# Swapping the order of score and output matmuls in a two-deep attention pipeline

## The edit

In the loop of TensorE, iteration v emitted turn(v + 1), score(v + 3), output(v); it now emits score(v + 2), turn(v + 1), output(v). Seen along the stream of instructions, score(v + 3) now stands behind output(v), in front of turn(v + 2), where it stood in front of output(v). At the opening of the SWA attention VectorE now does the rotary of query tile 8 (`queries(0)`) before the maxima of the second unit, and the scaling of tile 9 (`queries(1)`) before it copies the first unit's transposes; ScalarE adds the bias of tile 9 (`last_query(0)`) before its own copy of them.

```diff
@@ -827,10 +827,10 @@   (ScalarE)
                 for v in range(v0, last):
                     if v + 1 < last:
                         exps(v + 1)
+                    if last_query and v == v0:
+                        last_query(0)
                     if swa or v > v0:
                         evac(v)
-                    if last_query and v == v0:
-                        last_query(0)
                     if v > v0:
                         copy_weight(v - 1)
                     if last_query and v == v0 + 1:
@@ -1482,11 +1482,11 @@   (VectorE)
                 last = v0 + len(units)
                 maxima(v0)
                 if swa:
+                    queries(0)
                     maxima(v0 + 1)
-                    queries(0)
+                    queries(1)
                     evac(v0)
                     inverse_sums(v0)
-                    queries(1)
                 else:
                     last_chunk()
                     evac(v0)
@@ -2216,8 +2216,9 @@   (TensorE)
                     pe.wait_ge(freed, T0["swa"] + 8)
                     pe.wait_ge(tok_out, 6)
                     turn(v0)
-                score(v0 + 2)
                 for v in range(v0, last):
+                    if v + 2 < last:
+                        score(v + 2)
                     if v + 2 == last and not swa:
                         pe.wait_ge(p_exp, 2 * (last - 1))
                         merged_part(stage, 0, range(MERGED_PARTS[stage][0]))
@@ -2226,8 +2227,6 @@
                         output(v, False)
                     if v + 1 < last:
                         turn(v + 1, None if first else v)
-                    if v + 3 < last:
-                        score(v + 3)
                     if not first:
                         output(v, v + 1 < last)
```

## What the kernel has to compute

```python
def banded_attention(q, k, v, window, sinks=None):
    ...
        mask = (rel >= 0) & (rel < window) & (kpos[None, :] >= 0)
        s = jnp.einsum('bgrqd,bgkd->bgrqk', q_blk, kb).astype(jnp.float32) * scale
        if sinks is None:
            p = masked_softmax(s, mask)
        else:
            s = jnp.where(mask, s, -jnp.inf)
            sink = sinks.astype(jnp.float32)[None, :, :, None, None]
            m = jnp.maximum(jnp.max(s, axis=-1, keepdims=True), sink)
            p = jnp.exp(s - m)
            p = p / (jnp.sum(p, axis=-1, keepdims=True) + jnp.exp(sink - m))
        return jnp.einsum('bgrqk,bgkd->bgrqd', p.astype(vb.dtype), vb)
...
    # NSA, full causal branch over selected blocks
    s = jnp.einsum('bgrqd,bgqkd->bgrqk', q_c, kg).astype(jnp.float32) * scale
    p = masked_softmax(s, tmask[:, :, None])
    return jnp.einsum('bgrqk,bgqkd->bgrqd', p.astype(vg.dtype), vg)
```

## The kernel as it stood

| | before |
|---|---|
| median of 3 runs | 1582.38 us (1582.02 to 1582.91) |
| the profiled execution | 1582.02 us, span 1580.2 us |
| PE busy | 1557.6 us (99%) |
| DVE busy | 992.5 us (63%) |
| ACT busy | 625.2 us (40%) |
| POOL busy | 669.0 us (42%) |
| granted TensorE clock, mean | 0.997 |
| NSA attention loop in the trace | about 532 to 655 us |
| SWA attention loop in the trace | about 1116 to 1165 us |

### Profiler output for the unedited kernel

One profiled execution on the slowest core, in us unless ns is written; L12 is line 12 of the kernel. 1 busy time (PEld: TensorE's weight loads), 2 busy tenths in 40 slices (PEclk: granted clock), 3 DMA queues, 4 the chain that ended last, 5 costly groups with the idle time before them and its releaser, 6 DMA issues.

```text
span 1580.2 us, 21978 instructions
## 1 busy us (share of the span) xinstructions
PE 1557.6 (99%) x8401; PEld 1244.1 (79%) x8401; DVE 992.5 (63%) x1590; ACT 625.2 (40%) x1209; POOL 669.0 (42%) x486
## 2 busy tenths in 40 slices
PE   9999999999999999999999999999999999999997
PEld 7888757688888766788888888887678888888886
DVE  5999255567945688767565564457846655656444
ACT  5222334544543787442222223244844222223233
POOL 3444302055432464444444444444554444444443
PEclk9999999999999999999999999999999999999998
DMA  7222201034221000022232223223012223322331
GB/s 281 94 94 93 94 1 54 27 126 148 94 83 65 28 2 2 28 93 94 95 105 94 93 96 117 94 80 107 28 55 91 96 94 97 104 93 94 99 102 54
DMA packets 37817, 133.88 MB, mean 85 GB/s; under 512 B 4752, under 2 KB 5200, under 8 KB 37200
## 3 DMA queue, kind: packets, MB, share of 16 engines
q1 hardware_dynamic: 35840, 125.65, 23.9%
q10 hardware_dynamic: 1872, 6.82, 1.2%
HBM read 130.35 MB, written 2.10 MB: 84 GB/s over the span
## 4 chain that ended last, share of the span: by engine, by line
PE 87%; issue 5%; DVE 4%; ACT 2%; POOL 2%; DMA 0%; SPq 0%; DVEq 0%; ACTq 0%; POOLq 0%
PE ps L1721 18%; PE ps L1723 18%; PE ps L1722 18%; PE ps L2263 5%; PE ps L2262 5%; PE ps L2264 5%; PE ps L2203 3%; PE ps L2149 2%; PE ps L2169 2%; PE ps L1710 1%; DVE sb_arena L978 1%; ACT sb_arena L799 1%; PE ps L1853 1%; PE ps L1883 1%; PE ps L1906 1%
## 5 line engine op out<-in xcount | busy, mean ns | idle before, releaser
L494 POOL TENSOR_TENSOR sb_w_lo<-sb_raw,sb_w_hi 128x1024 fp32r<-128x1024 f32 x224 | 551.1, 2461 | 778.9 <-ACT sb_w_hi L525 733.6
L1721 PE MATMUL ps<-sb_x_hi,sb_w_hi 128*128 128x512 f32 x1280 | 502.0, 392 | 1.3 <-POOL sb_w_lo L494 1.3
L1723 PE MATMUL ps<-sb_x_hi,sb_w_lo 128*128 128x512 f32 x1280 | 498.3, 389 | 0.0
L1722 PE MATMUL ps<-sb_x_lo,sb_w_hi 128*128 128x512 f32 x1280 | 498.2, 389 | 0.0
L525 ACT CAST sb_w_hi<-sb_raw 128x1024 fp32r<-128x1024 f32 x226 | 237.7, 1052 | 637.0 <-PE ps L1723 430.1
L1721 PEld LDWEIGHTS ps<-sb_x_hi,sb_w_hi 128*128 128x128 f32 x1280 | 240.3, 188 | 53.5 <-issue 3.1
L1722 PEld LDWEIGHTS ps<-sb_x_lo,sb_w_hi 128*128 128x128 f32 x1280 | 240.3, 188 | 50.9 <-issue 1.4
L1723 PEld LDWEIGHTS ps<-sb_x_hi,sb_w_lo 128*128 128x128 f32 x1280 | 240.3, 188 | 50.0
L1542 DVE TENSOR_TENSOR sb_x_lo<-sb_arena,sb_x_hi 128x512 fp32r<-128x512 f32 x44 | 98.3, 2241 | 104.8 <-ACT sb_x_hi L864 104.8
L2263 PE MATMUL ps<-sb_x_lo,sb_w_hi 128*128 128x512 f32 x336 | 130.8, 389 | 0.0
L2264 PE MATMUL ps<-sb_x_hi,sb_w_lo 128*128 128x512 f32 x336 | 130.8, 389 | 0.0
(11 more groups left out here) (336 smaller groups left out, 1978.9 us busy)
## 6 DMA issues: line engine op xcount, KB each, us to landing
sb_raw<-in_w SPq DMA_DIRECT2D x227, 512.0 KB, 3.3
sb_arena<-in_cmp_w1k ACTq DMA_DIRECT2D x1, 2048.0 KB, 11.1
sb_arena<-in_cmp_w1v ACTq DMA_DIRECT2D x1, 2048.0 KB, 16.5
out<-sb_resid SPq DMA_DIRECT2D x6, 256.0 KB, 2.5
sb_resid<-in_x SPq DMA_DIRECT2D x5, 256.0 KB, 6.8
sb_arena<-in_pool_w SPq DMA_DIRECT2D x1, 1024.0 KB, 10.7
sb_arena<-in_invc SPq DMA_DIRECT2D x1, 1024.0 KB, 14.0
sb_resid<-in_x ACTq DMA_DIRECT2D x3, 256.0 KB, 6.4
```

The costliest lines, as they stand in the source:

```text
L494: nc.gpsimd.tensor_tensor(WL[:, w % SPL], raw[:, w % RAW], WH[:, w % SPL].bitcast(F32), ALU.subtract).then_inc(tile_split, 1)
L1721: mm(out, WH[:, s, k], XH[:, k], start=(k == 0), stop=False)
L1722: mm(out, WH[:, s, k], XL[:, k], start=False, stop=False)
L1723: ins = mm(out, WL[:, s, k], XH[:, k], start=False, stop=(k == KT - 1))
```

## Expected

TensorE was taken to bound most of the program, its work unchanged but its waits longer. Terms of 2.5, 2, 1.3, 2.5 and 0.5 us, together about 8.5, less a little for weight copies, gave 1590 us, range 1584.5 to 1596.

## On the chip

Change in run time: +1.1%.

The changed kernel takes 1599.75 us (median of 4 runs, 1598.34 to 1605.58) against 1582.64 us before (4 runs): 17.1 us slower, ratio 1.0111, 95% interval 1.0083 to 1.0139. The profiled execution took 1602.91 us, its span 1601.1 us.

The account below looks back on a forecast made before the run.

Parts of the forecast that it names:

- Maxima start as soon as scores end, so later scores delay everything behind them: NSA block 1: a later score makes maxima, exponentials, ScalarE's copy and transposes later; scores delayed about 1.0 us.
- Block 1, laid out in full: NSA block 1: steps make 6.5 us for two units, 3.25 for one against 2.9 to 3.0; 2.5 us slower.
- Blocks 2 and 3: "some slack": NSA blocks 2, 3: slack absorbs most delay; 0.12 us for each of 16 units, 2 us; then 0.08, 1.3 us.
- SWA, 2.5 us for the loop and 0.5 us for the opening: SWA: about half of 16 units lack other slack, 2.5 us; rotary ahead of the second maxima, 0.5 us.
- The weight copies that no longer wait give a little back: ScalarE's weight copies: no longer waiting for outputs, they take a little off the 8.5 us; no exact size.
- The rival that would have made the kernel faster: NSA: ScalarE's 21.6 us wait holds back exponentials; earlier outputs return a quarter, about 1577 us; chance of faster 0.07.

## Looking back

### Why the prediction was wrong: the right chain, with its cost in blocks 2 and 3 taken at half

The kernel became 17.1 us slower (1582.64 to 1599.75 us); the forecast was 7.6 us slower, 1590 us, with a range up to 1596 us. The direction and the chain held; the terms were too small, those of NSA blocks 2 and 3 above all.

**The main cause.** The new order puts the output matmuls of unit v ahead of the scores of unit v + 3 on TensorE. Maxima, exponentials, ScalarE's copy and the transposes follow from the scores one after the other, on three engines, and the transposes lead to the outputs and to the next scores of the same parity. This round is gone through once for two units. Before, in NSA block 3, it had 0.73 us of slack and TensorE's own work set the pace (5.44 us for two units); with 1.02 us of outputs put into it, and 0.15 us by which these start later behind the transposes than scores did, it sets the pace (5.88 us). With the new TensorE order alone the kernel took 1597.75 us, 14.8 us more than before. With an extra ScalarE copy in 32 units the old order lost only 2.0 us and the new one 6.5 us (1606.25 us): the step had slack before and lies on the critical path now. The Trainium skill, page "PSUM — Partial Sum Buffer", section "Engine vs sequencer instructions", says that matmuls start and complete in program order. The trace agrees: in block 3 of the changed kernel the scores start 1.02 us behind the start of the outputs, though nothing in them depends on the outputs.

**Maxima start as soon as scores end, so later scores delay everything behind them.** Right: from the start of the scores to the maxima it is 1.19 us in block 3 before and 1.18 after, and VectorE waited 1.6 us in all for scores in NSA before and 34.2 us after.

**Block 1, laid out in full: 6.5 us for two units, 2.5 us for 8 units.** Nearly right: two units took 6.6 us (3.47 and 3.13), and the block 2.9 us more. It was the one block whose chain had been summed step by step. The pace before had been taken as 2.9 to 3.0 us for a unit; over the block it was 2.76 (22.04 us for 8 units), and after the change 3.12, so both sides were read somewhat high. Block 0, with 8 units, had been put at nothing; where the clock stayed full in both kernels it took 0.3 us more (22.00 against 21.70 us).

**Blocks 2 and 3: "some slack", 0.12 and 0.08 us for a unit.** This is the step that failed. For two units, block 3 had 0.35 us of slack ahead of the exponentials and 0.38 ahead of the transposes. The outputs put in 1.02 us, and from the transposes to what stands behind them it became 0.76 us instead of 0.61, since outputs start later behind transposes than scores do. 1.02 + 0.15 - 0.73 is 0.44 us, 0.22 for a unit, not 0.08. In block 2 the same sum is 0.81 us of outputs and 0.18 of the later start less 0.5 of slack (0.05, 0.25 and 0.21 us): 0.49 us, 0.24 for a unit, not 0.12, which had come from 0.88 us of outputs less 0.6 of slack (0.28 us, strictly 0.14 for a unit). Over 32 units that is 7.4 us where 3.3 had been counted (in the traces the two stretches took 3.7 and 3.9 us more). A slack taken 0.1 us too large in block 2, a block 3 that was not summed at all, and a later start of 0.15 to 0.18 us that was left out halved the result.

**SWA, 2.5 us for the loop and 0.5 us for the opening.** Too small: in the traces SWA took 3.6 us more with the new loop alone and 1.0 us more with the new opening alone (1584.61 us for the kernel with only the new opening, 1.7 us more). Half of the units had been taken to have other slack. Together they made 5.8 us in the profiled execution. There the new opening leaves TensorE waiting 2.43 us for ScalarE's copy, up to 1134.97 us, and behind that wait the clock was at half for a stretch (us, busy time of the engines, granted clock, DMA share, GB/s):

```profile
1137.00:1139.00 2.00, 2.00 (x10) 1.34 (x10) 0.00 (x0) 1.46 (x3) 0.07 (x1) 0.50 0.00 0
```

With the new opening alone a wait of 2.42 us stands at the same place, and the clock stayed at 1.00 behind it.

**The weight copies that no longer wait give a little back.** ScalarE's wait for outputs fell from 21.6 to 2.1 us, and 28.9 us of waiting for the maxima took its place. What it had held back is seen in block 3: the exponentials started 1.20 us behind the maxima, right after a weight copy that had waited 0.63 us for outputs, and start 0.85 us behind them now. These 0.35 us are the first part of the slack above; they are in the sum already and give nothing on top of it. The terms of the forecast add up to 8.8 us; it said about 8.5 and came to 7.6 by what it took off here, so this made the miss larger. The rival that would have made the kernel faster (that this wait holds back the exponentials, and the time falls to 1577 us) was so far right about the exponentials, but they did not set the pace: TensorE was busy for 34.45 of 34.45 us in that stretch of the kernel before.

**What remains open.** The median difference of 17.1 us is close to the sum of the parts (14.8 us for the loop and 1.7 us for the opening, 16.5 us). Whether the two parts meet in SWA, with a lower clock behind the wait, rests on two profiles, of the changed kernel without and with the extra ScalarE copy (from the first output to the second 4.49 us in both, against 3.64 with the new loop alone), and was not isolated. Why outputs start later behind transposes than scores do is open too.

### What to carry to other kernels

In a loop that is software-pipelined over several engines, follow one unit round its whole dependence chain, count how many units one round covers, and compare that sum with the busiest engine's time; an instruction may stand between two links of the chain only if its length fits the slack that is left. Sum each shape by itself from the rows, its slack too (0.5 us had been taken as 0.6), and read the gap ahead of the moved instructions where they already stand in that order in the trace: here it was 0.15 us longer. A long wait of an engine, here 21.6 us, is no sign of time to be won while another engine has no idle time; it may be slack of the chain.

### What the runs showed of the hardware that was not expected

TensorE's clock fell to its lower level in NSA block 0 in three of the six profiled executions and not in the others; two of the six run the same instructions there and differ. The extra ScalarE copy, put into 32 units of blocks 2 and 3, does not touch block 0, so the kernel with it in the old order runs there what the kernel before runs. The windows of the two, in the columns us, PE, PEld, DVE, ACT and POOL busy (instructions), granted clock, DMA share and GB/s, first the kernel before:

```profile
533.00:538.00 5.00, 3.69 (x46) 2.44 (x46) 4.16 (x30) 4.89 (x27) 0.86 (x2) 1.00 0.00 2
538.00:543.00 5.00, 4.51 (x56) 2.85 (x52) 4.59 (x30) 4.74 (x23) 4.23 (x9) 1.00 0.00 0
543.00:548.00 5.00, 4.35 (x48) 2.90 (x49) 3.91 (x22) 4.21 (x21) 4.24 (x10) 1.00 0.02 5
```

The old order with the extra copy:

```profile
533.00:538.00 5.00, 3.69 (x42) 2.69 (x44) 3.60 (x24) 4.82 (x27) 1.15 (x2) 0.83 0.00 2
538.00:543.00 5.00, 5.00 (x41) 3.19 (x41) 3.02 (x19) 2.84 (x14) 3.07 (x8) 0.50 0.00 0
543.00:548.00 5.00, 5.00 (x38) 3.41 (x38) 3.28 (x19) 3.29 (x17) 2.93 (x5) 0.50 0.01 3
```

A granted 0.50 is 1.2 GHz, half of 2.4. TensorE had been busy for 3.69 of the 5 us in both, yet block 0 took 25.62 us in the one and 21.70 in the other: 3.9 us for the same work. The Trainium skill, page "TensorE: Matmul & The Clock Gate", section "What's actually happening", describes two levels of the clock set by how busy the array has recently been, and calls where the change falls variable from run to run; the trace agrees with the two levels and with the variation. Of the 2.1 us that block 0 lost in the profiled execution of the changed kernel, most are such a stretch (granted 0.57 from 538 to 546 us): the changed kernel with the extra copy ran block 0 at full clock and took 22.00 us there, 0.3 us more than before.
